# Down-projection of a decoder step: order of block loads, accumulation by the storing transfer, and the order of the last row sums

**Profiler page.** One profiled execution on the slowest core, in us unless ns is written; L12 is line 12 of the kernel. 1 busy time (PEld: TensorE's weight loads), 2 busy tenths in 40 slices (PEclk: granted clock), 3 DMA queues, 4 the chain that ended last, 5 costly groups with the idle time before them and its releaser, 6 DMA issues.

```text
span 3165.4 us, 56576 instructions
## 1 busy us (share of the span) xinstructions
PE 3062.7 (97%) x22411; PEld 2957.2 (93%) x22411; DVE 1915.5 (61%) x2277; ACT 1088.3 (34%) x1478; POOL 416.0 (13%) x681
## 2 busy tenths in 40 slices
PE   7999999999999999999999999999999989899897
PEld 6999998888888889999999999999999989899897
DVE  5222423545555555443368887878878777777875
ACT  3111322333333333122134333333343343533444
POOL 2720113211111100000000000000010010101000
PEclk7999998999999999999999999999999999999998
DMA  6354554333333333444423444535365364644544
GB/s 180 80 139 118 147 149 111 88 96 98 97 99 91 96 96 112 124 117 133 134 91 121 145 149 129 156 122 158 124 219 167 131 229 162 219 141 146 211 165 169
DMA packets 394394, 431.91 MB, mean 136 GB/s; under 512 B 19309, under 2 KB 349613, under 8 KB 390990
## 3 DMA queue, kind: packets, MB, share of 16 engines
q1 hardware_dynamic: 350694, 266.42, 29.3%
q0 software_dynamic: 43568, 163.65, 15.4%
HBM read 345.24 MB, written 92.73 MB: 138 GB/s over the span
## 4 chain that ended last, share of the span: by engine, by line
PE 81%; DVE 7%; DMA 5%; issue 3%; ACT 2%; POOL 0%; DVEq 0%; SPq 0%; POOLq 0%; ACTq 0%
PE PS L1919 36%; PE PS L2290 33%; PE PS L2132 3%; DMA b<-in_w_down_dram 2%; DVE ring_lo L1531 2%; PE PS L2125 2%; PE PS L2237 1%; ACT ring_hi L1057 1%; PE PS L2111 1%; DMA hid_r<-ffn_scratch 1%; PE PS L1953 1%; DMA xn<-in_x_sample_dram 1%; DMA x_scratch<-ffn_out 1%; PE PS L2113 1%; PE PS L1999 1%
## 5 line engine op out<-in xcount | busy, mean ns | idle before, releaser
L1919 PE MATMUL PS<-movA_hi,w_hi 128*128 128x288 f32 x2464 | 547.7, 304 | 7.4 <-DVE w_lo L1254 2.3
L1919 PE MATMUL PS<-movA_lo,w_hi 128*128 128x288 f32 x2464 | 530.8, 297 | 0.0
L1919 PE MATMUL PS<-movA_hi,w_lo 128*128 128x288 f32 x2464 | 530.7, 297 | 0.0
L2290 PE MATMUL PS<-hid_r,ring_hi 128*128 128x288 f32 x1984 | 500.6, 299 | 13.4 <-DVE ring_lo L1531 13.4
L2290 PE MATMUL PS<-a_hi,ring_hi 128*128 128x288 f32 x1488 | 444.1, 298 | 19.0 <-DVE a_lo L1777 7.2
L2290 PE MATMUL PS<-s_hi,ring_hi 128*128 128x288 f32 x1488 | 440.4, 296 | 7.6 <-DVE ring_lo L1531 7.6
L2290 PE MATMUL PS<-a_lo,ring_hi 128*128 128x288 f32 x1488 | 442.5, 297 | 0.0
L2290 PE MATMUL PS<-a_hi,ring_lo 128*128 128x288 f32 x1488 | 441.0, 296 | 0.0
L2290 PE MATMUL PS<-s_hi,ring_lo 128*128 128x288 f32 x1488 | 438.5, 295 | 0.0
L1919 PEld LDWEIGHTS PS<-movA_hi,w_hi 128*128 128x128 f32 x2464 | 399.2, 191 | 27.3 <-issue 21.5
L1919 PEld LDWEIGHTS PS<-movA_hi,w_lo 128*128 128x128 f32 x2464 | 400.4, 190 | 0.0
(11 more groups left out here) (349 smaller groups left out, 4878.5 us busy)
## 6 DMA issues: line engine op xcount, KB each, us to landing
b<-in_w_up_dram SPq DMA_DIRECT2D x64, 1024.0 KB, 5.7
b<-in_w_down_dram SPq DMA_DIRECT2D x64, 1024.0 KB, 6.5
raw<-in_w_in_dram SPq DMA_DIRECT2D x64, 512.0 KB, 5.0
raw<-in_w_in_dram SPq DMA_DIRECT2D x29, 1024.0 KB, 5.7
ffn_scratch<-ffn_out POOLq DMA_DIRECT2D x32, 576.0 KB, 3.5
x_tile<-x_scratch POOLq DMA_DIRECT2D x32, 576.0 KB, 7.0
x_scratch<-ffn_out POOLq DMA_DIRECT2D x62, 288.0 KB, 5.5
raw<-in_w_o_dram SPq DMA_DIRECT2D x16, 1024.0 KB, 6.0
```

Source lines behind the costliest of these rows:

```text
L1919: ins = pe.matmul(dst[:, h, :], w, x[:, k, HALF * h:HALF * h + HALF], start=first and j == 0 and a == 0, stop=last and j == len(ks) - 1 an ...
L2290: ins = pe.matmul(dst, w, x[:, k, :], start=j < 4 and k == 0 and a == 0, stop=k == 7 and a == 2, skip_group_check=j >= 4)
```

**Starting point.**

- median of 3 runs: 3157.82 us (3157.62 to 3161.19)
- profiled execution, its own time: 3166.92 us
- its span: 3165.4 us
- TensorE busy: 3062.7 us, 97% of the span
- VectorE busy: 1915.5 us, 61%
- ScalarE busy: 1088.3 us, 34%
- TensorE busy in 2500 to 2590 us (entry of the second group): 81.85 of 90 us, granted clock 0.94
- TensorE busy in 2395 to 2500 us (units of the first group): 105.00 of 105 us, clock 1.00
- TensorE waits by entry (windows 2320:2395, 2500:2590, 2690:2785, 2890:2982): 10.2, 8.1, 9.3, 8.7 us
- B2 at the first entry, in the chain of waits: 11.82 us
- VectorE's add of x2, one unit: 1.36 us
- VectorE's relu square at the first entry, without its sums: 1.28 us

**Task.**

```python
def rmsnorm(x, g):
    xf = x.astype(F32)
    y = xf * lax.rsqrt(jnp.mean(xf * xf, axis=-1, keepdims=True) + EPS)
    return (y * g.astype(F32)).astype(x.dtype)
...
    x = x + m @ w_o
    h = rmsnorm(x, g_mlp)
    return x + jnp.square(jax.nn.relu(h @ w_up)) @ w_down
...
    y_prompt = rmsnorm(xp, g_final)
    y_sample = rmsnorm(xs, g_final)
```

**Patch.** The entering unit's B2 weights now come ahead of all seven blocks (blocks 0 to 4 behind them, then the outputs of unit 6, then blocks 5 and 6). In the first three groups the outputs are added to x2 by the storing transfer itself (`accum_op`), so that VectorE's add and the load of the tile are gone there. At the end ScalarE does its squares between its scalings, four of the scalings go to VectorE, the row sums of squares are made in two parts in two PSUM banks and added by VectorE, and the turned tiles rotate over six banks for seven.

```diff
--- before.py
+++ after.py
@@ -285,7 +285,7 @@
 
             c, t = divmod(n, TT)
             rows = P if t < 4 else NS
-            return c, t, rows, (0, 1, 2, 3, 5, 6, 7)[n % 7]
+            return c, t, rows, (0, 1, 2, 3, 5, 6)[n % 6]
 
         def halves(t2d):
             return t2d.rearrange("p (h n) -> p h n", h=2)
@@ -314,7 +314,7 @@
             t1_copied t5_copied u2_made u3_made c11_done c_made f_made f_stored0 f_stored1
             f_squared f_summed xt_loaded x2_back0 x2_back1
             blk_loaded0 blk_loaded1 blk_loaded2 blk_loaded3 blk_loaded4 blk_loaded5 blk_loaded6
-            x_part x_scaled_out y_turned yn_act yn_dve y_stored""".split()
+            x_part x_scaled_act x_scaled_dve y_turned yn_act yn_dve y_stored""".split()
         S = {n: sem(n) for n in names}
         raw_full = [S["raw_full0"], S["raw_full1"]]
 
@@ -765,17 +765,22 @@
 
             def x2_put(g, d):
 
-                pool.wait_ge(S["f_made"], UNITS + 8 * g + d + 1)
+                if g < GROUPS - 1:
+                    u = SUMS + PARTS * g + d
+                    pool.wait_ge(S["c11_done"], u + 1)
+                    pool.wait_ge(S["c_made"], 3 * u + 3)
+                    if g:
+                        pool.wait_ge(S[f"f_stored{d % 2}"], 32 * (4 * g + 12 + d // 2 + 1))
+                else:
+                    pool.wait_ge(S["f_made"], UNITS + d + 1)
                 for e in range(2):
-                    pool.dma_start(x2_d[2 * d + e], Ft[d % 2][:, e, :]).then_inc(S[f"f_stored{d % 2}"], 16)
+                    pool.dma_start(x2_d[2 * d + e], Ft[d % 2][:, e, :], accum_op=ALU.add if g < GROUPS - 1 else ALU.bypass)\
+                        .then_inc(S[f"f_stored{d % 2}"], 16)
 
             def xt_load(d):
+
+                pool.wait_ge(S[f"f_stored{d % 2}"], 32 * (4 * GROUPS + 8 + d // 2 + 1))
                 pool.dma_start(xt[:], x2_d[2 * d:2 * d + 2].rearrange("k p t -> p k t")).then_inc(S["xt_loaded"], 16)
-
-            def xt_next(g, d):
-
-                pool.wait_ge(S[f"f_stored{d % 2}"], 32 * (4 * g + 12 + d // 2 + 1))
-                xt_load(d)
 
             BLOCKS = ((0, A11_lo), (5, S2_lo), (4, block_of(H_r, 1, 1)), (1, block_of(H_r, 1, 0)), (2, A12_lo),
                       (6, block_of(H_r, 0, 1)), (3, A22_lo))
@@ -795,42 +800,43 @@
                     f_store(g, k, k % 2)
             for k in range(6):
                 f_store(GROUPS - 1, k, k % 2)
-            def later_blocks(g):
-
-                block_load(g, 1)
-                pool.wait_ge(S["b2_full"], 16 * (SUMS + PARTS * g + PLAIN + 1))
-                for j in range(2, PRODUCTS):
+            def next_blocks(g, js):
+                for j in js:
+                    if j == 0:
+                        pool.wait_ge(S["b2_full"], 16 * (SUMS + PARTS * g + PLAIN + 1))
                     block_load(g, j)
 
-            block_load(0, 0)
+            next_blocks(0, range(5))
             f_store(GROUPS - 1, 6, 0)
-            later_blocks(0)
+            next_blocks(0, range(5, PRODUCTS))
             f_store(GROUPS - 1, 7, 1)
             for b in range(2):
                 pool.wait_ge(S[f"f_stored{b}"], 16 * UNITS)
                 pool.wait_ge(S[f"x2_stored{b}"], 16 * 8)
-            xt_load(0)
+            def out_load(q, n, j):
+
+                pool.wait_ge(S["prod_done"], 8 * PLAIN + PRODUCTS * (SUMS + PARTS * GROUPS - 1) + j)
+                for h in range(2):
+                    pool.wait_ge(S[f"f_stored{h}"], 32 * (4 * GROUPS + 12 + (4 - h if q else 2)))
+                pool.dma_start(xo[q][:, 0:n, :], x2_d[8 * q:8 * q + n].rearrange("k p t -> p k t")).then_inc(S[f"x2_back{q}"], 16)
+
             for g in range(GROUPS):
                 for d in range(1, PARTS):
+                    if d == PARTS - 1 and g == GROUPS - 1:
+                        out_load(0, 8, 1)
                     if d == PARTS - 1 and g < GROUPS - 1:
-                        block_load(g + 1, 0)
+                        next_blocks(g + 1, range(5))
                     x2_put(g, d - 1)
-                    if g:
-                        xt_next(g, d)
-                    else:
+                    if g == GROUPS - 1:
                         xt_load(d)
                     if d == PARTS - 1 and g < GROUPS - 1:
-                        later_blocks(g + 1)
+                        next_blocks(g + 1, range(5, PRODUCTS))
                 if g < GROUPS - 1:
                     x2_put(g, PARTS - 1)
-                    xt_next(g + 1, 0)
-
-            last = 8 * PLAIN + PRODUCTS * (SUMS + PARTS * GROUPS - 1)
-            for q, (b, j) in enumerate(((8, 1), (6, 2))):
-                pool.wait_ge(S["prod_done"], last + j)
-                for h in range(2):
-                    pool.wait_ge(S[f"f_stored{h}"], 32 * (4 * GROUPS + 12 + (4 - h if q else 2)))
-                pool.dma_start(xo[q][:, 0:b, :], x2_d[8 * q:8 * q + b].rearrange("k p t -> p k t")).then_inc(S[f"x2_back{q}"], 16)
+                if g == GROUPS - 2:
+                    xt_load(0)
+
+            out_load(1, 6, 2)
 
 
         @block.scalar
@@ -1207,28 +1213,30 @@
 
             def out_scale(m):
                 x = xo[m // 8][:, m % 8, :]
-                act.activation(x, x, ACT.Copy, scale=gfin[:, m:m + 1]).then_inc(S["x_scaled_out"], 1)
+                act.activation(x, x, ACT.Copy, scale=gfin[:, m:m + 1]).then_inc(S["x_scaled_act"], 1)
 
             act.wait_ge(S["x2_back0"], 16)
-            for m in range(8):
+            for m in range(4):
                 out_scale(m)
             act.wait_ge(S["prod_done"], 8 * PLAIN + PRODUCTS * end - 2)
             act.wait_ge(S["f_stored1"], 16 * (UNITS + 8 * GROUPS - 2))
             act.wait_ge(S["sq_used"], KT + 1 + 2 * 6)
             c11_out(end - 1, 1)
-            act.wait_ge(S["x2_back1"], 16)
-            for m in range(8, 12):
+            for m in range(4, 6):
                 out_scale(m)
             act.wait_ge(S["x_part"], 2)
             act.activation(Ft[1][:, 0, 0:HALF], xo[1][:, 6, 0:HALF], ACT.Square).then_inc(S["sq_ready"], 1)
             act.wait_ge(S["x_part"], 3)
             act.activation(Ft[1][:, 1, :], xo[1][:, 7, :], ACT.Square).then_inc(S["sq_ready"], 1)
+            for m in range(6, 8):
+                out_scale(m)
             act.wait_ge(S["x_part"], 4)
             act.activation(Ft[1][:, 0, HALF:], xo[1][:, 6, HALF:], ACT.Square).then_inc(S["sq_ready"], 1)
+            act.wait_ge(S["x2_back1"], 16)
+            for m in (12, 13):
+                out_scale(m)
             act.wait_ge(S["root_in"], 3)
             act.activation(st5[2][:, 0:TT], st5[1][:, 0:TT], ACT.Sqrt).then_inc(S["root_done"], 1)
-            for m in (12, 13):
-                out_scale(m)
             act.wait_ge(S["sq_ready"], KT + PARTS + 2)
             for m in (15, 14):
                 out_scale(m)
@@ -1781,7 +1789,7 @@
                 u = PARTS * g + SUMS + d
                 dve.wait_ge(S["c11_done"], u + 1)
                 dve.wait_ge(S["c_made"], 3 * u + 3)
-                dve.wait_ge(S["xt_loaded"], 16 * PARTS * g + 16 * d + 16)
+                dve.wait_ge(S["xt_loaded"], 16 * d + 16)
                 dve.tensor_tensor(out, Ft[d % 2][:], xt[:], ALU.add).then_inc(S["f_made"], 1)
 
             def final_add(d):
@@ -1853,18 +1861,21 @@
             def added(g, d):
                 return lambda u, v: x2_add(g, d, Ft[d % 2][:])
 
+            def kept(u, v):
+                pass
+
             down_unit(0, 0, relu_square)
             with dve.Fori(0, GROUPS - 1) as g:
                 for d in range(1, PARTS):
-                    down_unit(g, d, added(g, d - 1))
-                down_unit(g + 1, 0, added(g, PARTS - 1))
+                    down_unit(g, d, kept)
+                down_unit(g + 1, 0, kept)
             for d in range(1, PARTS):
                 down_unit(GROUPS - 1, d, added(GROUPS - 1, d - 1), last=True)
             u = SUMS + PARTS * GROUPS - 1
             sum3(u, 1)
             dve.wait_ge(S["f_stored1"], 16 * (UNITS + 8 * GROUPS - 2))
             c22_out(u, 1)
-            dve.wait_ge(S["xt_loaded"], 16 * PARTS * GROUPS)
+            dve.wait_ge(S["xt_loaded"], 16 * PARTS)
             dve.wait_ge(S["u2_made"], u + 1)
             f = Ft[1]
             dve.tensor_tensor(f[:, 0, HALF:], U2[:], xt[:, 0, HALF:], ALU.add).then_inc(S["f_summed"], 1)
@@ -1883,10 +1894,21 @@
             dve.wait_ge(S["prod_done"], 8 * PLAIN + PRODUCTS * u + 7)
             dve.tensor_tensor(xo[1][:, 6, HALF:], bank(1, 3), f[:, 0, HALF:], ALU.add).then_inc(S["x_part"], 1)
 
+            dve.wait_ge(S["x2_back1"], 16)
+            for m in range(4):
+                x = xo[1][:, m, :]
+                dve.tensor_scalar(x, x, gfin[:, 8 + m:9 + m], None, ALU.mult).then_inc(S["x_scaled_dve"], 1)
+
             v, r, q = (st5[j][:, 0:TT] for j in (1, 2, 3))
             dve.wait_ge(S["sq_summed"], 3)
-            seq(dve.tensor_scalar(st5[1][:, 0:4], PS[:, 4, 0:4], 1.0 / D, EPS, ALU.mult, ALU.add))
```

(33 more changed lines are left out.)

**Effect.** About level: a run takes 0.16% less time than it did.

| | before | changed |
|---|---|---|
| median of 12 runs | 3160.99 us (3157.62 to 3166.29) | 3157.55 us (3143.34 to 3161.72) |
| ratio, with its 95% interval | | 0.9984 (0.9976 to 0.9992) |
| profiled execution: span | 3165.4 us | 3156.5 us |

What follows compares the result with a forecast made beforehand. TensorE is fully busy inside the groups, so only the four entries (36 us of waits) and the end can change. 7.5 - 6 - 2 = about -0.5 us, taken as -1.8 us for VectorE's idle time: 3156 us, range 3146 to 3164.

Steps and rivals of the forecast that it cites:

- at the entries B2 lands some 7 us earlier: Four group entries: B2 6.7 us earlier, 9.2 us more VectorE work, 1.4 us back for the add; together +7.5 us.
- VectorE's adds, gone from the first three groups: Entries: the add gone from VectorE gives 1.36 us back per entry, none at the first entry.
- another 5 to 7 us come back in the units behind the entries: Units behind the entries: adds and tile loads gone, VectorE no longer lags; 5 to 7 us back by estimate.
- the end gives 2 us, by halving the small sums: Last square to first statistic, 4.7 us: half the ten small sums run earlier, -2.2 us, with 0.3 us more on VectorE.
- VectorE has idle time at the entries that gives another 1 to 2 us: Entries: VectorE idle time the sum does not count; total taken as -1.8 us instead of about -0.5 us.
- The strongest other outcome: Three entries: slow accumulating transfers hold up blocks 5 and 6, 3 us each, 3167 us; chance of slower 0.16.

**Why the time moved as little as it did, and where the prediction was right and wrong.**

**Main cause.** Two effects pull against each other. The end of the program, from the last large product to the last instruction, became 10.3 us shorter (32.2 to 21.8 us), by the timelines mainly because ScalarE does six of its scalings ahead of the squares for twelve, and TensorE no longer stands there and falls to half clock; the four entries of the down-projection's groups became together 5.7 us longer, because two blocks are now loaded and split behind the weights. Of the rest of the difference between the two profiles (8.9 us; the paired runs differ by about 5 us), 2.0 us lie ahead of everything that was changed. Both halves were tested by undoing them. With blocks 0 and 1 loaded ahead of the entering unit's second weights B2 again, and all else as changed, the entries went from 61.5 to 55.0 us above undisturbed units, and the kernel's ratio to the one before from 0.9984 to 0.9965. With the whole end put back the ratio was 1.0025 and the end took 30.3 us, so that 8.5 us of the 10.3 are the new end's own; whether the other 1.9 come from the rest of the change or from the one profiled execution before is open.

**Step: at the entries B2 lands some 7 us earlier, but blocks 0 and 1 move behind it, and VectorE, which paces the entry, has 9.2 us of work more between block 0 and block 2: a net loss of 7.5 us over four entries. Right in the path and the sign, too large in size.** In the trace of the changed kernel B2 took 5.49 us (13.50 before), block 0 6.64 us behind it, its high part 2.14 us; VectorE began block 0's low part at 2551.15 us after standing 9.07 us, and block 2's at 2559.87, 8.7 us later; before, it began block 2's at 2558.33. The loss was 5.7 us, and 5.1 us if the mean of the six profiled kernels with the new order (60.5 us) is set against that of the two with the old one (55.4 us). The forecast set the order alone at +4.2 us at the first entry and +2.5 at each other, 11.7 us, before the adds were counted. VectorE began block 2 later by 2.2, 1.4, 1.7 and 1.7 us, 7.0 us in all, counted from the start of the old group's last unit; with only the order of the blocks put back, the entries gave back 6.5 us. The mis-sized terms are at the second entry the weights, 8.0 us sooner where 6.7 was counted, the block load, 6.64 us for 5.94, and VectorE's run, 8.7 for 9.2: -8.0 + 0.7 + 8.7 = +1.4 us. That the net loss came out near 7.5 us all the same is partly luck, since the clock took back part of what the missing adds gave. The Trainium skill, page "DMA: Bandwidth & Descriptors", section on the anatomy of one DMA on the GpSimd path, gives such a transfer a fixed part of about 2 us and the rest by its bytes; for 1152 KB that would be an estimate of 4.7 us. The traces have 5.6 to 6.9 us for block 0, the first of five issued together, and the measurement decides.

**Step: VectorE's adds, gone from the first three groups, give 1.4 us at each of three entries. Right for VectorE, not for the time.** VectorE's run through the last five of the seven blocks became shorter by 1.3 us at each of the three (from 22.6 to 21.3 us). With the old order of blocks and no adds, TensorE began the last product of the entering unit 1.5, 0.8 and 1.5 us earlier. But the three entries changed by -1.5, +0.7 and -0.1 us against the kernel before: at the later two the granted clock fell (0.65 and 0.66 over that product, 1.00 at the second entry), and the product took 4.6 and 4.4 us for 3.1. TensorE had stood some 2 us ahead of this product at all three, so its wait alone does not tell them apart. The sum had no term for the clock. In the changed kernel the same fall stands at the second entry (0.65, 4.6 us), and in the six profiled kernels with the new order at 4 of the 18 entries without adds, so it comes and goes between executions.

**Step: another 5 to 7 us come back in the units behind the entries, since VectorE no longer lags there. Wrong.** The waits of TensorE for low weight operands that this was read from, 22.8 us in all before the change, lie with 20.8 us inside the four entries. Between the entries only 5.6 us were lost in all before, and 3.5 us with the change. Most of it is 2.0 us in the last unit of a turn of TensorE's loop over the groups, twice, and 1.5 us to 1.8 us remain there with the change; the same unit of the other groups has none. That it belongs to the loop is argued from its place, not tested. Of the 2.2 us gained here, 1.5 us are one unit that ran 1.6 us long before, where the granted clock fell for a moment (0.98 between 2785 and 2890 us, 1.00 with the change).

**Step: the end gives 2 us, by halving the small sums. Wrong by a factor of four to five, and for the wrong reason.** The sum began at the last square (3140.57 us) and never asked what held this square up. What did stands in ScalarE's timeline: eight scalings (5.44 us) ahead of its copy of the last unit's first block, four more (2.76 us) ahead of the squares, while VectorE waited 8.5 us for that copy and TensorE's first turning matmuls 2.7 us:

```profile
3135.84 0.46 DVE L1876 TENSOR_TENSOR x_out<-ffn_out,x_tile 128x288 f32<-128x288 f32 x1 [8.51 <-ACT ffn_out L1138]
```

The last square started 7.3 us behind the last large product before and 0.8 us with the change: 6.5 of the 10.3 us. From that square to the reading of the sums it was 4.7 us before and 2.5 us now, which is the 2.2 us that were forecast, but halving gives at most 0.3 us of them: with the sums in one part again and all else new they were read 2.4 us behind the end of the square (2.1 in two parts), and with the old end but two parts the end took 30.0 us (30.3 in one). The rest is the clock. The last 1.6 us lie behind the sums, where the turning matmuls had run at half clock too. TensorE's row for two stretches of 5 us (window, us, then busy (x) of TensorE, its loads, VectorE, ScalarE and GpSimd, then the granted clock, DMA share and GB/s), before and with the change:

```profile
3136.00:3141.00 5.00, 1.56 (x8) 1.16 (x8) 1.80 (x4) 3.81 (x7) 0.00 (x0) 0.52 0.00 0
3141.00:3146.00 5.00, 4.84 (x24) 4.84 (x25) 0.37 (x3) 0.38 (x3) 0.00 (x0) 0.50 0.02 3
```

```profile
3136.00:3141.00 5.00, 4.15 (x37) 3.88 (x37) 4.41 (x16) 4.18 (x8) 0.00 (x0) 1.00 0.00 2
3141.00:3146.00 5.00, 5.00 (x48) 5.00 (x47) 4.38 (x8) 4.25 (x7) 0.00 (x0) 1.00 0.96 324
```

TensorE was busy 1.56 of 5 us before and was granted half the clock (1.2 GHz) for the small matmuls, which then took 4.2 us; with the change it was busy 4.15 of 5 us at full clock (2.4 GHz), and they took about 2.4 us. The Trainium skill, page "TensorE: Matmul & The Clock Gate", Part 1, says that the throttled state is the default and activity releases it. The traces agree: TensorE came to the small matmuls at 0.50 behind its waits of 2.67 and 3.60 us, and kept 1.00 where it went on from the large products with hardly a wait.

Of the single causes in the end, putting all eight scalings back ahead of the copy alone cost 2.8 us (24.6 us), issuing the read-back of x2 late alone 0.5 us (22.3 us), one part instead of two at most 0.3 us. They do not add up to the 8.5 us that the whole old end costs. What is left, some 5 us, was not run by itself: by the timeline it is the other four scalings between copy and squares, now VectorE's, with the clock that falls when the waits add up, but this split is argued, not shown.

**Step: VectorE has idle time at the entries that gives another 1 to 2 us. Unfounded:** it was taken on top without a row.

**The strongest other outcome, accumulating transfers that hold up the blocks behind them, did not come.** With them, and the old order of the blocks, the entries took 55.0 us (55.8 before). From issue to landing the stores took 5.6 us (median; 48 of the 62 accumulate) against 5.5 us for plain ones.

**The whole.** The forecast was 3156 us, a small gain more likely a tie, and 3157.55 us was measured, 0.16% below the kernel before in paired runs. That the two figures are so close is luck. The forecast meant -1.8 us, reckoned from a median of three runs (3157.8 us), where twelve runs of the same kernel have 3161.0; measured were about -5 us. And errors of opposite sign stand in the sum: 2 us counted at the end, where it was 8.5 to 10.3, against 6 us counted between the entries, where it was 2.

**What to carry to other kernels.**

When several loads share a queue, do not ask only which one is late, but what stands behind each in the program order of the engine that paces the stretch: here weights that came 8 us sooner lost to two blocks whose splitting had until then been done between VectorE's waits for those weights and for the block behind them. Read the end of a program backwards from the last instruction and do not stop at the first neat interval: at every step ask what its engine did just before, and whether that work was needed by anyone yet. A wait of TensorE in front of short matmuls can be paid twice, in the wait and in the clock behind it: here they took 4.2 us behind a wait of 3.6 us and 2.4 us without one. And the microsecond that VectorE gains in a stretch is TensorE's only if the clock holds: read the granted clock of each product before such a gain is put into a sum.

**What the runs showed that was not expected.**

- The accumulating stores of 288 KB were no slower to land than plain ones. The profile page's row of DMA issues for the changed kernel (KB each, median us to landing), of which 48 accumulate, has 5.6 us where before had 5.5; GpSimd spends more to issue a pair, 1.75 us against 1.09. But the DMA engines were busier for fewer bytes: through the down-projection GpSimd's queue moved 56.9 MB in 27.6% of the sixteen engines' time, where it had moved 71.7 MB in 23.3%.

```profile
x_scratch<-ffn_out POOLq DMA_DIRECT2D x62, 288.0 KB, 5.6
```

- A store that is issued behind a large load on the same queue landed about with it: in the last unit the two stores of 288 KB took 2.8 us (median) ahead of the read-back of 2304 KB, and 9.0 us behind it. That is why the earlier read-back brought only 0.5 us.
